# A hybrid decoder block on one core: GpSimd's split residues in instructions of 512 elements a partition

## The chip, the core and the metric

The kernel runs on one core of one Trainium2 chip. The metric is the device time of one execution in microseconds (us). The core's engines are TensorE (PE in the profile, its weight loads PEld), VectorE (DVE), ScalarE (ACT), GpSimd (POOL) and SyncE (SP), which here only starts transfers. They run their own instruction streams and meet through semaphores. PE writes to PSUM, eight banks of 128 partitions by 512 floats; the other data lies in SBUF.

## The reference

One layer on x of 1024 tokens by 1024 channels, float32:

```python
a = rmsnorm(h, ln_mix[i])
z = a @ w_in[i]
q, k, v, g_out, g_lr, u = jnp.split(z, splits, axis=-1)
gk = jax.nn.log_sigmoid((g_lr @ w_gate_lr[i] + b_gate[i]).astype(jnp.float32)) / GLA_GATE_NORM
o = gla_chunked(...)                       # 4 heads, chunked gated linear attention
o = rmsnorm(o, gla_norm[i]).reshape(B, T, GLA_VAL).astype(h.dtype)
o = o * jax.nn.silu(g_out)
y_pool = multiscale_pool(u, w_pool[i], pool_scale[i])   # windows 2, 4, 8, 16
mix = jnp.concatenate([o, y_pool], axis=-1) @ w_out[i]
h = h + mix
f = rmsnorm(h, ln_ffn[i])
h = h + (jax.nn.silu(f @ w_ffn_gate[i]) * (f @ w_ffn_up[i])) @ w_ffn_down[i]
e = rmsnorm(h, ln_ple[i])
h = h + jax.nn.sigmoid(e @ w_ple_gate[i]) * (p[i].astype(h.dtype) @ w_ple_proj[i])
```

and a last rmsnorm.

## The kernel before

Every large product is made of three matmuls on split operands. An operand is rounded to `fp32r` as its `hi` part, and the residue `raw - hi` is its `lo` part; the product is hi·hi + lo·hi + hi·lo (lines 1443 to 1445, 1641 to 1643). Activations have their hi part from ACT and their lo part from DVE. Weights have hi from ACT and lo from GpSimd.

The program has four stages. The **mixer** takes nine blocks of input projection weights, numbered 0 to 8, each of 256 columns (2048 elements a partition) but block 0, which has 1024. Two slots, `w_raw`, `w_hi` and `w_lo` 0 and 1, take even and odd blocks. For block b, ACT's `block_hi(b)` (line 611) rounds `w_raw` to `w_hi` once PE has finished with block b - 2, GpSimd's `lo_half` (line 471) writes `w_lo` in one instruction, and PE waits for `w_lo_ready` before the first of the block's four units. Between units PE does the small products of the attention part ("fills"). Blocks 9 to 12 are the **out projection**: it multiplies `mix_hi` and `mix_lo`, of which the four attention tiles of each half of the tokens are split by ACT and DVE (`mix_lo`, line 1175) and the four pooled tiles by ACT and GpSimd (line 526, one instruction of 4x512 for each half c; PE waits for `y_lo`). The **FFN** is a loop over groups of 256 columns; its weights go through a ring of entries of 512 elements (`r_hi`, `r_lo`, line 534). The **PLE** stage has four gate blocks of 2048 elements (`g_lo`, `gate_lo`, line 573) and projections (`pp_lo`, `p_lo`).

The order on each engine is that of the code. GpSimd's stream in the mixer is: block_lo(0) to block_lo(5), windowed sums 0 and 1 for the pooling, block_lo(6), windowed(2), block_lo(7), windowed(3), block_lo(8), block_lo(9), the two pooled halves, block_lo(10) to (12). DVE's stream has the drains of PSUM and, among them, operations on two tensors of SBUF: `k_scale` (line 1068, 2048 elements) beside block 7's split, `o_scale` (line 1169, four of 512) beside the first pooled half, `o_low` (line 1175, four of 512) beside block 10's, and `e_low` (line 961) beside the PLE operands. PE waits for all four of `o_scale` before its fills "ot" (line 1535), for `o_low` tile by tile in the out projection's units, and for DVE's additions to `h` (line 1324) to have banks back in the last FFN group.

Of the kernel before, what the change touches and what calls it, by code (L numbers as in the profile page):

```python
# [25 lines left out]
F32 = mybir.dt.float32  # L26
F32R = mybir.dt.float32r
U32 = mybir.dt.uint32
ALU = mybir.AluOpType
# [5 lines left out]
KT = D // P  # L35
TC = 512
# [3 lines left out]
HEADS, DK, DV = 4, 64, 128  # L40
# [5 lines left out]
BW = 256  # L46
BT = BW // P
WINDOWS = (2, 4, 8, 16)
NG = len(WINDOWS)
# [12 lines left out]
Z_Q, Z_K, Z_U, Z_G = 0, 2, 8, 12  # L62
# [52 lines left out]
def hybrid_block(nc, x_t, p_t, gains_in, w_in, w_gate_lr, b_gate, w_pool, w_out, w_ffn_gate, w_ffn_up,  # L115
                 w_ffn_down, w_ple_gate, w_ple_proj, consts, out):
    ctx = ExitStack()
    with ctx:
# [4 lines left out]
        def at(name, shape, offset, dt=F32):  # L123
            return nc.alloc_sbuf_tensor_at(name, shape, dt, offset=offset)
# [4 lines left out]
        mix_hi = at("mix_hi", [P, KT, T], A0, F32R)  # L129
        mix_lo = at("mix_lo", [P, KT, T], A0 + 32 * KB, F32R)  # L130
# [17 lines left out]
        g_raw = [at(f"g_raw{s}", [P, KT * BW], A0 + o * KB) for s, o in enumerate((0, 40))]  # L148
        g_hi = [at(f"g_hi{s}", [P, KT * BW], A0 + o * KB, F32R) for s, o in enumerate((8, 24))]
        g_lo = [at(f"g_lo{s}", [P, KT * BW], A0 + o * KB, F32R) for s, o in enumerate((16, 32))]  # L150

        z = at("z", [P, 16, T], B0)
# [25 lines left out]
        w_raw = [at(f"w_raw{s}", [P, KT * BW], o) for s, o in enumerate(slot_at)]  # L178
        w_hi = [at(f"w_hi{s}", [P, KT * BW], o + 8 * KB, F32R) for s, o in enumerate(slot_at)]
        w_lo = [at(f"w_lo{s}", [P, KT * BW], o + 16 * KB, F32R) for s, o in enumerate(slot_at)]  # L180
# [54 lines left out]
        def sem(name):  # L235
            return ctx.enter_context(nc.semaphore(name))
# [32 lines left out]
        w_lo_ready = [sem(f"w_lo_ready{s}") for s in range(2)]  # L269
# [7 lines left out]
        g_lo_ready = [sem(f"g_lo_ready{s}") for s in range(2)]  # L277
# [16 lines left out]
        y_hi, y_lo = sem("y_hi"), sem("y_lo")  # L294
# [28 lines left out]
        def both(c):  # L323
            return slice(c * TC, (c + 1) * TC)
# [143 lines left out]
        def _(pool):  # L468
            def lo_half(s, n, size):
                pool.wait_ge(w_hi_ready[s], n + 1)  # L470
                nc.gpsimd.tensor_tensor(w_lo[s][:, 0:size], w_raw[s][:, 0:size], w_hi[s][:, 0:size].bitcast(F32),  # L471
                                        ALU.subtract).then_inc(w_lo_ready[s], 1)

            nc.gpsimd.memset(ones[:], 1.0).then_inc(ones_ready, 1)
            for r in range(2):
# [28 lines left out]
            def block_lo(b):  # L504
                s, n = slot_of(b)
                lo_half(s, n, KT * (P * BLOCKS_IN[b][1] if b < NB else BW))
# [16 lines left out]
            block_lo(NB)  # L523
            for c in range(NC):
                pool.wait_ge(y_hi, c + 1)
                nc.gpsimd.tensor_tensor(mix_lo[:, HEADS:KT, both(c)], z[:, Z_U:Z_U + NG, both(c)],
                                        mix_hi[:, HEADS:KT, both(c)].bitcast(F32), ALU.subtract).then_inc(y_lo, 1)
            for b in range(NB + 1, NB + 4):
                block_lo(b)

# [39 lines left out]

            def gate_lo(b):
                pool.wait_ge(g_hi_ready[b % 2], b // 2 + 1)
                nc.gpsimd.tensor_tensor(g_lo[b % 2][:], g_raw[b % 2][:], g_hi[b % 2][:].bitcast(F32), ALU.subtract
                                        ).then_inc(g_lo_ready[b % 2], 1)

            def proj_lo(b):
                pool.wait_ge(pp_hi_ready, b + 1)
                nc.gpsimd.tensor_tensor(pp_lo[:], pp_raw[:], pp_hi[:].bitcast(F32), ALU.subtract).then_inc(pp_lo_ready, 1)

            gate_lo(0)  # L580
            proj_lo(0)
            pool.wait_ge(gu_ready, 2 * GROUPS)
# [12 lines left out]
            for b in range(1, 4):  # L595
                gate_lo(b)
                proj_lo(b)
# [1207 lines left out]
```

## Time and profile before

| | |
|---|---|
| time, median of 3 runs | 1188.25 us (1187.63 to 1189.57) |
| the profiled execution | 1186.3 us, span 1184.4 us |
| PE / PEld busy | 1143.8 us (97%) / 946.2 us (80%) |
| DVE, ACT, POOL busy | 648.4, 406.4, 577.7 us |
| mean granted TensorE clock | 0.986 of 2.4 GHz |

The span is what the hardware profiler saw, from the first instruction to the last. Busy times don't add up, since the engines overlap. PE is busy nearly throughout, so a change tells in the time where it makes PE's few idle stretches longer or shorter.

### The profile page before, as it was taken

Reading aid. Unit: us, or ns where it says so; the run is one execution under the profiler, and the core shown is the slowest. Engines: PE = TensorE matmul, PEld = TensorE weight load, DVE = VectorE, ACT = ScalarE, POOL = GpSimd, SP = SyncE. Lnnn points to the kernel's source line nnn. Section 1 sums busy time; section 2 is a strip of 40 time slices with the busy share of each in tenths; the row PEclk is TensorE's granted clock in tenths of the full one; section 3 lists DMA queues with packets and bytes.
Section 4 is the critical chain, followed back from the end, with each engine's and each line's share of the span. In section 5 each row is a group of like instructions: output and inputs, shape, how many; then the busy total and the mean of one; then the engine's idle time right before and its main releaser. Section 6 shows DMA issues by size and latency. Waiting matters only on the chain.

```text
span 1184.4 us, 15018 instructions
## 1 busy us (share of the span) xinstructions
PE 1143.8 (97%) x5592; PEld 946.2 (80%) x5592; DVE 648.4 (55%) x750; ACT 406.4 (34%) x634; POOL 577.7 (49%) x369
## 2 busy tenths in 40 slices
PE   6999999999999989999999999999999999999994
PEld 5788899777788778888888888888888888778883
DVE  6546568538645954545454545454545454784435
ACT  6331112145334543333333333333333332473422
POOL 2111245505114775656565656565656565781103
PEclk9999999999999999999999999999999999999997
DMA  6211100103301111111111111111111110501003
GB/s 236 89 37 36 37 26 13 71 1 120 129 1 36 54 54 54 53 53 53 53 53 53 53 53 53 53 53 53 53 53 53 53 51 15 183 1 45 9 1 142
DMA packets 22694, 67.76 MB, mean 57 GB/s; under 512 B 2417, under 2 KB 3330, under 8 KB 20610
## 3 DMA queue, kind: packets, MB, share of 16 engines
q1 hardware_dynamic: 22658, 67.26, 16.1%
q8 instruction: 25, 0.41, 0.1%
q14 instruction: 11, 0.09, 0.0%
HBM read 63.06 MB, written 4.19 MB: 57 GB/s over the span
## 4 chain that ended last, share of the span: by engine, by line
PE 37%; POOL 30%; issue 23%; DVE 6%; DMA 2%; ACT 2%; POOLq 1%; SPq 0%; DVEq 0%; ACTq 0%
POOL r_lo L534 18%; PE pb L1443 10%; PE pb L1444 10%; PE pb L1445 10%; POOL raw_b L552 4%; POOL raw_a L550 3%; POOL s_sum L545 2%; POOL raw_a L548 2%; PE pb L1570 2%; DVE t_raw L1258 1%; DVE sums L971 1%; PE pb L1554 1%; DMA w_raw<-in_w_in_dram 1%; PE pb L1531 1%; PE pb L1516 1%
## 5 line engine op out<-in xcount | busy, mean ns | idle before, releaser
L471 POOL TENSOR_TENSOR w_lo<-w_raw,w_hi 128x2048 fp32r<-128x2048 f32 (+1 forms) x12 | 56.4, 4702 | 197.1 <-ACT w_hi L611 197.1
L1324 DVE TENSOR_TENSOR h<-h,pb 128x512 f32<-128x512 f32 x176 | 116.9, 682 | 51.9 <-PE pb L1445 50.8
L534 POOL TENSOR_TENSOR r_lo<-raw_b,r_hi 128x512 fp32r<-128x512 f32 x66 | 96.0, 1455 | 100.5 <-ACT r_hi L738 100.5
L1641 PE MATMUL pb<-t_hi,r_hi 128*128 128x512 f32 x352 | 137.5, 391 | 0.0
L1643 PE MATMUL pb<-t_hi,r_lo 128*128 128x512 f32 x352 | 137.0, 389 | 0.0
L1642 PE MATMUL pb<-t_lo,r_hi 128*128 128x512 f32 x352 | 136.9, 389 | 0.0
L534 POOL TENSOR_TENSOR r_lo<-raw_a,r_hi 128x512 fp32r<-128x512 f32 x66 | 89.9, 1363 | 94.0 <-ACT r_hi L738 94.0
L1443 PE MATMUL pb<-gu_hi,r_hi 128*128 128x512 f32 x320 | 124.5, 389 | 0.0
L1444 PE MATMUL pb<-gu_lo,r_hi 128*128 128x512 f32 x320 | 124.5, 389 | 0.0
L1445 PE MATMUL pb<-gu_hi,r_lo 128*128 128x512 f32 x320 | 124.5, 389 | 0.0
L738 ACT CAST r_hi<-raw_b 128x512 fp32r<-128x512 f32 x66 | 41.0, 622 | 203.3 <-POOL raw_b L552 143.9
L1641 PE MATMUL pb<-b_hi,r_hi 128*128 128x512 f32 x264 | 104.2, 395 | 6.0 <-ACT c_s L773 3.5
L1642 PE MATMUL pb<-b_lo,r_hi 128*128 128x512 f32 x264 | 104.1, 394 | 0.0
L1643 PE MATMUL pb<-b_hi,r_lo 128*128 128x512 f32 x264 | 103.9, 394 | 0.0
L1279 DVE TENSOR_TENSOR up_c<-c_s,pb 128x512 f32<-128x512 f32 x40 | 26.6, 686 | 134.3 <-PE pb L1643 80.7
L1443 PE MATMUL pb<-a_hi,w_hi 128*128 128x512 f32 x208 | 86.8, 417 | 10.7 <-POOL w_lo L471 10.7
L755 ACT COPY c_s<-pb 128x512 f32<-128x512 f32 x80 | 47.1, 588 | 121.2 <-PE pb L1643 121.0
L1279 DVE TENSOR_TENSOR gate_c<-c_s,pb 128x512 f32<-128x512 f32 x40 | 26.6, 686 | 108.3 <-PE pb L1643 55.4
L534 POOL TENSOR_TENSOR r_lo<-raw_d,r_hi 128x512 fp32r<-128x512 f32 x44 | 58.5, 1334 | 51.4 <-ACT r_hi L738 51.4
L1445 PE MATMUL pb<-a_hi,w_lo 128*128 128x512 f32 x208 | 83.2, 400 | 0.0
L1444 PE MATMUL pb<-a_lo,w_hi 128*128 128x512 f32 x208 | 83.1, 399 | 0.0
L1641 PEld LDWEIGHTS pb<-t_hi,r_hi 128*128 128x128 f32 x352 | 66.2, 188 | 14.0 <-issue 0.2
(203 smaller groups left out, 2610.8 us busy)
## 6 DMA issues: line engine op xcount, KB each, us to landing
raw_d<-in_w_ffn_down_dram SPq DMA_DIRECT2D x22, 512.0 KB, 3.5
w_raw<-in_w_in_dram SPq DMA_DIRECT2D x8, 1024.0 KB, 5.3
raw_a<-in_w_ffn_gate_dram SPq DMA_DIRECT2D x11, 512.0 KB, 3.4
raw_b<-in_w_ffn_gate_dram SPq DMA_DIRECT2D x11, 512.0 KB, 4.2
raw_a<-in_w_ffn_up_dram SPq DMA_DIRECT2D x11, 512.0 KB, 3.8
raw_b<-in_w_ffn_up_dram SPq DMA_DIRECT2D x11, 512.0 KB, 4.6
h<-in_x_t_dram SPq DMA_DIRECT2D x16, 256.0 KB, 6.5
w_raw<-in_w_out_dram SPq DMA_DIRECT2D x4, 1024.0 KB, 5.8
```

The costliest lines, as they stand in the source:

```text
L471: nc.gpsimd.tensor_tensor(w_lo[s][:, 0:size], w_raw[s][:, 0:size], w_hi[s][:, 0:size].bitcast(F32), ALU.subtract).then_inc(w_lo_ready[s], 1)
L534: nc.gpsimd.tensor_tensor(r_lo[q % RING][:].rearrange("p (k n) -> p k n", k=kts), src, r_hi[q % RING][:].bitcast(F32).rearrange("p (k n) - ...
L552: nc.gpsimd.tensor_tensor(p12, p12, p11, ALU.subtract).then_inc(sum_done, 1)
L755: nc.scalar.copy(dst[:], bank[:]).then_inc(copy_done, 1)
L1279: V.tensor_tensor(dst, copied[:], bank[:], ALU.add).then_inc(c_done, 1)
L1324: V.tensor_tensor(h[:, m, both(c)], h[:, m, both(c)], aux.bank(F_DOWN + n)[:], ALU.add).then_inc(aux.drained, 1)
L1443: M(bank, w_h, x_h, start=start, stop=False)
L1444: M(bank, w_h, x_l, start=False, stop=False)
L1445: return M(bank, w_l, x_h, start=False, stop=stop)
L1641: M(bank[:], wh[:, k, :], x_h[:, k, :], start=start and k == 0, stop=False, skip_group_check=True)
L1642: M(bank[:], wh[:, k, :], x_l[:, k, :], start=False, stop=False, skip_group_check=True)
L1643: i = M(bank[:], wl[:, k, :], x_h[:, k, :], start=False, stop=k == HK - 1, skip_group_check=True)
```

## The change

Each GpSimd split of a whole block is written as instructions of 512 elements a partition (TC = 512): four for a block of 2048, two for block 0. Each pooled half is written as four instructions, one for each tile. The last of a group signals the semaphore that the one instruction signalled, so nothing that waits for it can start earlier in the group. Block 1's half on GpSimd (line 511), the ring's entries, `pp_lo` and `p_lo` stay as they are.

```diff
             def lo_half(s, n, size):
                 pool.wait_ge(w_hi_ready[s], n + 1)
-                nc.gpsimd.tensor_tensor(w_lo[s][:, 0:size], w_raw[s][:, 0:size], w_hi[s][:, 0:size].bitcast(F32),
-                                        ALU.subtract).then_inc(w_lo_ready[s], 1)
+                for p in range(0, size, TC):
+                    i = nc.gpsimd.tensor_tensor(w_lo[s][:, p:p + TC], w_raw[s][:, p:p + TC],
+                                                w_hi[s][:, p:p + TC].bitcast(F32), ALU.subtract)
+                i.then_inc(w_lo_ready[s], 1)
...
             for c in range(NC):
                 pool.wait_ge(y_hi, c + 1)
-                nc.gpsimd.tensor_tensor(mix_lo[:, HEADS:KT, both(c)], z[:, Z_U:Z_U + NG, both(c)],
-                                        mix_hi[:, HEADS:KT, both(c)].bitcast(F32), ALU.subtract).then_inc(y_lo, 1)
+                for g in range(NG):
+                    i = nc.gpsimd.tensor_tensor(mix_lo[:, HEADS + g, both(c)], z[:, Z_U + g, both(c)],
+                                                mix_hi[:, HEADS + g, both(c)].bitcast(F32), ALU.subtract)
+                i.then_inc(y_lo, 1)
...
             def gate_lo(b):
                 pool.wait_ge(g_hi_ready[b % 2], b // 2 + 1)
-                nc.gpsimd.tensor_tensor(g_lo[b % 2][:], g_raw[b % 2][:], g_hi[b % 2][:].bitcast(F32), ALU.subtract
-                                        ).then_inc(g_lo_ready[b % 2], 1)
+                for p in range(0, KT * BW, TC):
+                    i = nc.gpsimd.tensor_tensor(g_lo[b % 2][:, p:p + TC], g_raw[b % 2][:, p:p + TC],
+                                                g_hi[b % 2][:, p:p + TC].bitcast(F32), ALU.subtract)
+                i.then_inc(g_lo_ready[b % 2], 1)
```

On GpSimd, around block 7 (its split is the row with `w_lo1_110`; `head_t` and `window` belong to the windowed sums 2 and 3), the program before has:

```order
L502 TENSOR_TENSOR head_t_148<-window_86,inv_t_147 128x8
L471 TENSOR_TENSOR w_lo1_110<-w_raw1_106,w_hi1_108 128x2048
L496 TENSOR_TENSOR window_86<-z_78 128x1023
L497 COPY window_86<-z_78 128x1
L496 TENSOR_TENSOR window_86<-window_86 128x1022
```

The same place of the changed program:

```order
L504 TENSOR_TENSOR head_t_148<-window_86,inv_t_147 128x8
L472 TENSOR_TENSOR w_lo1_110<-w_raw1_106,w_hi1_108 128x512 x4
L498 TENSOR_TENSOR window_86<-z_78 128x1023
L499 COPY window_86<-z_78 128x1
L498 TENSOR_TENSOR window_86<-window_86 128x1022
```

One row has become four instructions in the same place; nothing has moved past another.

On GpSimd, from block 8 over block 9 and the two pooled halves (`mix_lo`) to blocks 10 and 11, before:

```order
L471 TENSOR_TENSOR w_lo0_109<-w_raw0_105,w_hi0_107 128x2048
L471 TENSOR_TENSOR w_lo1_110<-w_raw1_106,w_hi1_108 128x2048
L526 TENSOR_TENSOR mix_lo_52<-z_78,mix_hi_51 128x4x512 x2
L471 TENSOR_TENSOR w_lo0_109<-w_raw0_105,w_hi0_107 128x2048
L471 TENSOR_TENSOR w_lo1_110<-w_raw1_106,w_hi1_108 128x2048
```

And in the changed program:

```order
L472 TENSOR_TENSOR w_lo0_109<-w_raw0_105,w_hi0_107 128x512 x4
L472 TENSOR_TENSOR w_lo1_110<-w_raw1_106,w_hi1_108 128x512 x4
L529 TENSOR_TENSOR mix_lo_52<-z_78,mix_hi_51 128x512 x8
L472 TENSOR_TENSOR w_lo0_109<-w_raw0_105,w_hi0_107 128x512 x4
L472 TENSOR_TENSOR w_lo1_110<-w_raw1_106,w_hi1_108 128x512 x4
```

Here too only the number of instructions differs: 24 where there were 6 (the row of `mix_lo` stands for 2 before and 8 now).

## Rows read from the trace of the kernel before

**Rows 1.** The page, busy time of each engine and share of the span.
```profile
PE 1143.8 (97%) x5592; PEld 946.2 (80%) x5592; DVE 648.4 (55%) x750; ACT 406.4 (34%) x634; POOL 577.7 (49%) x369
```

**Rows 2.** Waits of PE: us in total, times, longest.
```profile
PE pb L1443 <- POOL w_lo L471: 11.5, 2, 10.7
```

**Rows 3.** Timeline of POOL: start, us, what; the idle time before it in brackets.
```profile
264.36 4.57 POOL L471 TENSOR_TENSOR w_lo<-w_raw,w_hi 128x2048 fp32r<-128x2048 f32 x1 [35.90 <-ACT w_hi L611]
...
359.98 1.29 POOL L534 TENSOR_TENSOR r_lo<-raw_a,r_hi 128x512 fp32r<-128x512 f32 x1 [20.23 <-ACT r_hi L738]
361.23 1.28 POOL L545 TENSOR_TENSOR s_sum<-raw_a,raw_b 128x512 f32<-128x512 f32 x1
```

**Rows 4.** Timeline, 382 to 392, DVE and POOL.
```profile
386.45 1.76 DVE L1258 SCALAR_TENSOR_TENSOR t_raw<-h,gains_all,f 128x512 f32<-128x512 f32 x1
...
385.94 1.73 POOL L534 TENSOR_TENSOR r_lo<-raw_b,r_hi 128x512 fp32r<-128x512 f32 x1
387.63 1.72 POOL L548 TENSOR_TENSOR raw_a<-raw_a 128x512 f32<-128x512 f32 x1
```

**Rows 5.** Timeline around block 6's split, POOL and PE.
```profile
169.37 4.91 POOL L471 TENSOR_TENSOR w_lo<-w_raw,w_hi 128x2048 fp32r<-128x2048 f32 x1 [0.55 <-ACT w_hi L611]
...
174.33 0.39 PE L1443 MATMUL pb<-w_hi,a_hi 128*128 128x256 f32 x1 [0.83 <-POOL w_lo L471]
```

**Rows 6.** Timeline around block 7's split, POOL, DVE and PE.
```profile
201.60 4.63 POOL L471 TENSOR_TENSOR w_lo<-w_raw,w_hi 128x2048 fp32r<-128x2048 f32 x1 [13.27 <-ACT w_hi L611]
206.17 3.96 POOL L496 TENSOR_TENSOR window<-z 128x1023 f32<-128x1023 f32 x1
...
210.34 1.89 POOL L496 TENSOR_TENSOR window<-window 128x1022 f32<-128x1022 f32 x1
...
203.96 4.43 DVE L1068 TENSOR_TENSOR z<-z,scaled 128x2048 f32<-128x2048 f32 x1
...
217.38 1.21 DVE L1153 SCALAR_TENSOR_TENSOR z<-window,z 128x1008 f32<-128x1008 f32 x1 [8.40 <-POOL head_t L502]
...
206.43 0.40 PE L1443 MATMUL pb<-a_hi,w_hi 128*128 128x512 f32 x1
206.66 0.40 PE L1444 MATMUL pb<-a_lo,w_hi 128*128 128x512 f32 x1
```

**Rows 7.** Timeline around the first pooled half, POOL, DVE and PE.
```profile
268.87 4.62 POOL L526 TENSOR_TENSOR mix_lo<-z,mix_hi 128x2048 fp32r<-128x2048 f32 x1
...
269.37 6.47 DVE L1169 TENSOR_TENSOR o_tok<-o_tok,o_stat 128x512 f32<-128x512 f32 x4
...
275.90 1.97 PE L1535 MATMUL pb<-ident,o_tok 128*128 128x128 f32 x16 [2.35 <-DVE o_tok L1169]
```

**Rows 8.** Timeline around block 10's split, DVE, POOL and PE.
```profile
291.96 7.04 DVE L1175 TENSOR_TENSOR mix_lo<-gated,mix_hi 128x512 fp32r<-128x512 f32 x4
...
292.21 5.05 POOL L471 TENSOR_TENSOR w_lo<-w_raw,w_hi 128x2048 fp32r<-128x2048 f32 x1
...
297.86 0.50 PE L1443 MATMUL pb<-mix_hi,w_hi 128*128 128x512 f32 x1 [1.20 <-DVE mix_lo L1175]
```

**Rows 9.** Timeline at the start of the PLE stage, POOL, DVE and PE.
```profile
1022.58 5.13 POOL L573 TENSOR_TENSOR g_lo<-g_raw,g_hi 128x2048 fp32r<-128x2048 f32 x1 [2.86 <-ACT g_hi L882]
...
1028.93 5.19 POOL L585 TENSOR_TENSOR p_lo<-p_raw,p_hi 128x1024 fp32r<-128x1024 f32 x2
...
1029.55 2.32 DVE L961 SCALAR_TENSOR_TENSOR e_lo<-h,gains_all,e_hi 128x512 fp32r<-128x512 f32 x1 [2.20 <-ACT e_hi L626]
...
1032.62 0.47 PE L1443 MATMUL pb<-end_hi,r_hi 128*128 128x512 f32 x1 [0.56 <-DVE h L1324]
```

**Rows 10.** Stretches: us, busy PE PEld DVE ACT POOL, granted clock, DMA share, GB/s.
```profile
396.00:400.00 4.00, 2.76 (x7) 2.19 (x8) 4.00 (x5) 3.27 (x7) 3.95 (x3) 0.67 0.02 4
272.00:276.00 4.00, 1.65 (x8) 1.04 (x7) 4.00 (x5) 0.00 (x0) 1.49 (x1) 1.00 0.73 258
```

**Rows 11.** Timeline of PE, 30 to 33, the row with an idle time.
```profile
32.17 1.12 PE L1481 MATMUL pb<-sums,ones 128*128 128x512 f32 x2 [1.36 <-DVE sums L943]
```

## The prediction

> **What bounds the kernel now.** I read the busy times first: PE is busy 97% of the span and GpSimd 49% [rows 1]. GpSimd's added time matters only where PE, or something PE waits for, stands behind it. So I read PE's waits next, and then the timeline of PE for each wait, with DVE and GpSimd beside it. By name PE waits for a block's split twice, 11.5 us, of which 10.7 is the start of the program [rows 2]; the other is block 6 [rows 5]. Three more waits name DVE, but the rows show DVE itself held up while GpSimd works: at 275.90 [rows 7], at 297.86 [rows 8] and at 1032.62 [rows 9]. The sixth place has no wait at all and is the one to look for: block 7's split ends at 201.60 + 4.63 = 206.23, and PE takes the block up at 206.43, without idling [rows 6]. Its cover is 0.2 us.
>
> **How DVE and GpSimd share.** In [rows 6] DVE's `k_scale` starts at 203.96, in the middle of the split, and lasts 4.43 us; GpSimd's next instruction starts at 206.17 and lasts 3.96 where its like takes 1.89 at 210.34. 
>
> The Trainium skill has this rule under "SBUF — State Buffer", section "Who interferes with whom": the pair of ports that DVE and GpSimd share is held for a whole instruction, and a DVE instruction with two SBUF inputs contends with a GpSimd one that reads SBUF. The trace agrees (the 4.43 and 3.96 us above). By that rule the change cuts both ways: DVE waits for a shorter instruction, and GpSimd's group is open to being interrupted three times.
>
> **The change, part by part.**
>
> *Price of a split alone.* Four instructions take 3 x 1.25 + 1.29 = 5.04 us, against 4.57 for one [rows 3]: 0.47 us more for each of the 11 blocks of 2048, the 2 pooled halves and the 4 gate blocks, and about 0.16 for block 0. That is some 8 us on GpSimd, and it counts only at the places below. Elsewhere PE does not idle, and the split lies ahead of its block by more than the half microsecond.
>
> *Start.* PE starts when block 0's split is done. Two pieces cost 0.16 more, and a DVE `a_lo` gets a turn between them, some 0.6. PE starts up to 0.8 later, but it idles 1.36 us at 32.17 for a chain of DVE that starts with the loads and not with PE [rows 11]. I take 0, bounds 0 and 0.3.
>
> *Block 6.* PE idles 0.83 us for the split [rows 5], so all of the 0.47 is on the path: **+0.5** (bounds 0.4 and 0.6; nothing that PE does next is early enough to take it back, since everything to 275 is released by PE).
>
> *Block 7.* The group starts at 201.60. `k_scale` asks at 203.96, when two pieces are done or nearly so; it gets its turn before the third or the fourth, and GpSimd waits 2.07 us for it. The block is ready at 201.60 + 4.63 + 0.47 + 2.07 = 208.77, and PE starts 0.05 after that, as at block 6 (174.28 to 174.33). Against 206.43 that is **+2.4**. The place of the turn doesn't matter so long as `k_scale` gets in before the last piece. Bounds: +0.3, if it doesn't get in, and 2.6. Behind it on GpSimd stands windowed(3), and DVE waits for that until 217.38 [rows 6]; it used to wait 2.07 us for `k_scale` itself, which is now done before it, so it ends only 0.5 later. PE has moved by 2.4, so this wait stays hidden.
>
> *First pooled half.* `o_scale`'s four instructions ask at 269.37, wait for the half's end (268.87 + 4.62) and end at 275.84, which makes 0.61 each; PE starts at 275.90 after idling 2.35 [rows 7]. Block 9's split now ends near 269.40, so who is first at that moment is open. If DVE is, its fourth ends at 269.40 + 0.61 + 3 x 1.72 = 275.17, 0.7 sooner; if a GpSimd piece is, at 269.36 + 1.10 + 0.61 + 5.16 = 276.23, 0.4 later. A burst of four against four pieces gains nothing from taking turns. I take the middle, **-0.1** (bounds -0.7 and +0.4).
>
> *Block 10.* `o_low`'s first waits for the second pooled half, its second for all of block 10's split: PE idles 1.20 us at 297.86 [rows 8]. Now the half ends near 292.21 + 0.47 = 292.68, the first ends near 293.2, and the others every 1.72 after: 294.9, 296.6, 298.4. PE would come to the second at 296.66 and to the fourth 6 matmuls at 0.23 [rows 6] later, at 298.0, and waits 0.4 there: **-0.8** (bounds -1.2 and -0.3).
>
> *PLE.* `g_lo`(0) ends 0.47 later and pushes `p_lo`(0), a single instruction of 1024, from 1028.93 to 1029.40. DVE's `e_lo` asks at 1029.55 and is behind it as before [rows 9], so DVE's additions to `h`, for which PE idles at 1032.62, all shift: **+0.5** (bounds -0.6, if DVE slips in first, and 0.6). The other gate blocks are split while PE runs without idling: 0.
>
> *Clock.* The granted clock fell to 0.67 of full speed in 396 to 400, around an idle time of PE, and stayed at 1.00 in 272 to 276 with a longer one [rows 10]. The 2.4 us before block 7 are such an idle time. In 396 to 400 the lower level (1.2 GHz) took a third of 4 us of full speed, 1.3 us, and a part of the stretch may lie outside these 4 us. One such stretch, with an even chance: **+0.7** (bounds 0 and 2.0).
>
> The Trainium skill ("TensorE: Matmul & The Clock Gate") says that an idle array drops to 1.2 GHz and needs a busy time to come back, and that this varies from run to run with the chip's own phase. Taken alone the rule makes the new idle time cost more than the rows do; the two rows here show both outcomes, and I keep to them.
>
> Sum: 0 + 0.5 + 2.4 - 0.1 - 0.8 + 0.5 + 0.7 = **+3.2 us**. The profiled execution took 1186.3 us (span 1184.4 and 1.9 around it), which would become 1189.5. It lies 2.0 below the median of the runs, 1188.25; moved to the median, the forecast is **1191.4 us**.
>
> **The rivals.**
>
> *GpSimd keeps the port through its four pieces* and DVE waits for the last. For it: each row of [rows 4] may hold an instruction that waited for something else as well. Against it: 1.72 us for both engines at once. Then block 7 costs 0.3, block 6 0.5, the first pooled half and block 10 0.5 each (as one long instruction of 5.04), PLE 0.5: +2.3, 1190.5 us.
>
> *DVE's queue goes first, not slower.* Once DVE has its turn it runs its whole burst while GpSimd waits. Place: `o_scale` at 269.40 would end at 271.9, before PE is there, and the 2.35 us are gone; `o_low` would end at 295.1, and the 1.20 are gone. With block 6, 7 and PLE at +3.4 and no clock term that makes -0.2, 1188.1 us. It decides if the second `o_scale` follows the first within 0.7 us. Against it: in [rows 4] GpSimd's start every 1.69 us though DVE has more queued.
>
> *Block 7 is not exposed.* If PE comes to block 7 later (a longer stretch at the low clock before 206), or `k_scale` waits out the group, the largest term goes, and the clock's with it: 0.5 + 0.3 - 0.1 - 0.8 + 0.5 = +0.4, 1188.7 us. The cover of 0.2 us says how little lateness of PE it takes to eat part of it, and 2.4 us how much to eat it all.
>
> **How the numbers follow.** Chances: forecast 0.62, GpSimd keeps the port 0.12, DVE first 0.12, block 7 not exposed 0.14. What this measurement can tell from no change is about 0.2%, 2.4 us, so below 1190.6 is "same". The forecast's own range, +1.4 to +5.0, lies above that for four fifths, and the first rival for a third, 0.58 with a little of the others; faster by over 2.4 us needs the DVE-first case with all bounds at their good end, 0.08 with what I have not thought of; same 0.34. The range takes in the rivals but for the lower half of DVE first, and the forecast up to a whole stretch at the lower clock and the upper bounds of two terms: 1188.0 to 1193.8.
>
> **What would show it.** In the changed trace: pieces 1.25 us apart where DVE has no two-input work; block 7's group with one piece of some 3.3 us, its end near 208.8, and a new wait of PE for `w_lo` of over 2 us there; block 6's wait at 1.3; `o_scale`'s four spread over 5.8 us and PE's wait for it within 0.7 of 2.35; PE's wait for `o_low` shorter. It is wrong if `k_scale` lies outside the group, if `o_scale` runs in one go, or if PE starts block 7 unhindered.

## The result, and the profile after

The changed kernel took 1191.45 us (median of 13 runs, 1189.51 to 1194.32) and the kernel before 1188.06 us (13 runs, 1187.05 to 1189.86). The ratio is 1.0029, with a 95% interval of 1.0021 to 1.0038: slower by 3.4 us, 2.5 to 4.5. The forecast was 1191.4, in a range of 1188.0 to 1193.8. In the experiments further down, one execution of the kernel before and one of `b7_512_1536` took over 2960 us; the ratios leave them out.

From the page of the changed kernel: its span, and the busy time of each engine with its share of the span and its number of instructions.

```profile
span 1191.9 us, 15070 instructions
...
PE 1146.7 (96%) x5592; PEld 948.9 (80%) x5592; DVE 640.9 (54%) x750; ACT 406.4 (34%) x634; POOL 592.8 (50%) x421
```

This execution took 1193.67 us, 2.2 above its median; the one shown of before lay 1.8 below its own. So the 7.5 us between the two spans overstate the change, and what follows is read place by place. GpSimd has 52 instructions more and is busy 15.1 us longer against [rows 1], about 8 us by the price of a split and the rest as turns of DVE that now lie inside its groups. DVE is busy 7.5 us less; where the rows below show one of its instructions shortened, it is because it waits less inside its own span (`k_scale`, 2.34 us for 4.43). Neither sum says anything of the time of the kernel: that is in PE's waits (us in total, times, longest):

```profile
PE pb L1449 <- POOL w_lo L472: 16.5, 3, 11.6
...
PE pb L1541 <- DVE o_tok L1175: 2.7, 1, 2.7
...
PE pb L1449 <- DVE h L1330: 1.4, 2, 0.9
...
PE pb L1449 <- DVE end_lo L1326: 0.4, 1, 0.4
PE pb L1449 <- DVE mix_lo L1181: 0.3, 1, 0.3
```

Against [rows 2] PE waits for a block's split three times and not twice. The third is block 7. The timeline there, GpSimd, DVE and PE (start, us):

```profile
203.95 2.55 POOL L472 TENSOR_TENSOR w_lo<-w_raw,w_hi 128x512 fp32r<-128x512 f32 x2 [15.18 <-ACT w_hi L617]
206.47 3.31 POOL L472 TENSOR_TENSOR w_lo<-w_raw,w_hi 128x512 fp32r<-128x512 f32 x1
...
203.95 7.05 POOL L472 TENSOR_TENSOR w_lo<-w_raw,w_hi 128x512 fp32r<-128x512 f32 x4 [15.18 <-ACT w_hi L617]
...
206.32 2.34 DVE L1074 TENSOR_TENSOR z<-z,scaled 128x2048 f32<-128x2048 f32 x1
...
211.06 0.79 PE L1449 MATMUL pb<-a_hi,w_hi 128*128 128x512 f32 x1 [3.62 <-POOL w_lo L472]
```

`k_scale` asks at 206.32 and lasts 2.34, where it lasted 4.43 in [rows 6]: the piece that is running ends at 206.50, and it waits no more than these 0.2 us. GpSimd pays. Its first two pieces take 2.55, the third takes 3.31, since it stands behind `k_scale` for 2 us, and the group 7.05 where it was 4.63. PE idles 3.62 us where it had gone on without a wait.

Not all of the 3.62 us comes from the pieces. In one instruction the group would have ended near 203.95 + 4.63 = 208.6, and PE, whose last matmul ahead of block 7 ends at 207.4, would have idled 1.2 us all the same; the pieces and the turn make the other 2.4. The 1.2 come from where the granted clock was low before this place. Two stretches of the kernel before, then the same two of this one (busy PE, PEld, DVE, ACT, POOL, clock, DMA share, GB/s):

```profile
176.00:180.00 4.00, 4.00 (x36) 4.00 (x35) 4.00 (x4) 0.00 (x0) 2.86 (x2) 1.00 0.55 227
200.00:204.00 4.00, 4.00 (x25) 4.00 (x25) 4.00 (x3) 3.98 (x3) 2.40 (x1) 0.65 0.00 0
...
176.00:180.00 4.00, 4.00 (x23) 4.00 (x23) 4.00 (x5) 0.00 (x0) 2.43 (x1) 0.59 0.75 262
200.00:204.00 4.00, 4.00 (x36) 4.00 (x36) 3.10 (x4) 3.84 (x3) 0.05 (x1) 1.00 0.00 0
```

Before, PE ran at the low clock from about 199.4 to 202.8, when ACT had already begun the work that leads to the split (197.82); that delayed PE and not the split, and PE came to the block just after it was ready. Here the low clock fell some 20 us sooner and delayed the split as well (the group starts 28.8 us after PE's start of block 6, against 27.3), and PE ran at full clock up to block 7. So the cover of 0.2 us that the prediction read from [rows 6] hangs on where a low clock falls. Why it fell in another place is not shown.

Block 6, the first pooled half and the second half with block 10, in this order:

```profile
169.79 5.34 POOL L472 TENSOR_TENSOR w_lo<-w_raw,w_hi 128x512 fp32r<-128x512 f32 x4 [0.54 <-ACT w_hi L617]
...
175.19 0.39 PE L1449 MATMUL pb<-w_hi,a_hi 128*128 128x256 f32 x1 [1.27 <-POOL w_lo L472]
...
276.23 6.33 POOL L529 TENSOR_TENSOR mix_lo<-z,mix_hi 128x512 fp32r<-128x512 f32 x4
...
276.29 6.82 DVE L1175 TENSOR_TENSOR o_tok<-o_tok,o_stat 128x512 f32<-128x512 f32 x4
...
299.25 6.34 DVE L1181 TENSOR_TENSOR mix_lo<-gated,mix_hi 128x512 fp32r<-128x512 f32 x4
...
299.91 6.84 POOL L472 TENSOR_TENSOR w_lo<-w_raw,w_hi 128x512 fp32r<-128x512 f32 x4
...
305.65 0.50 PE L1449 MATMUL pb<-mix_hi,w_hi 128*128 128x512 f32 x1 [0.35 <-DVE mix_lo L1181]
```

PE's wait for block 6 went from 0.83 in [rows 5] to 1.27. At the first pooled half GpSimd's four and DVE's four now cover the same 6 to 7 us, 1.7 for each pair, and DVE's burst is no shorter than the 6.47 of [rows 7]. At block 10 the wait went from 1.20 in [rows 8] to 0.35.

The granted clock around PE's new idle time, in the same columns:

```profile
204.00:208.00 4.00, 3.44 (x29) 3.23 (x27) 4.00 (x3) 2.97 (x2) 4.00 (x3) 1.00 0.01 2
208.00:212.00 4.00, 0.94 (x2) 0.83 (x3) 1.26 (x2) 0.00 (x0) 4.00 (x3) 0.75 0.06 6
212.00:216.00 4.00, 4.00 (x11) 3.05 (x10) 0.00 (x0) 0.00 (x0) 3.84 (x5) 0.50 0.68 256
216.00:220.00 4.00, 4.00 (x21) 3.29 (x20) 0.00 (x0) 0.00 (x0) 3.84 (x5) 0.90 0.02 4
```

PE is idle from 207.4 to 211.1 and works at 1.2 GHz until after 216. In the 8 us from 212 it loses 2.0 + 0.4 = 2.4 us of full speed; the kernel before has 1.00 in all of these stretches.

### The profile page after: what moved, and what is told of

The parts are those of the page before. It is cut to its first block, busy times and chain, and to the rows that moved or that the text cites. A ratio compares the mean times of both kernels' runs of the same rounds, so it can differ in the third digit from the quotient of the medians.

```text
span 1191.9 us, 15070 instructions
## 1 busy us (share of the span) xinstructions
PE 1146.7 (96%) x5592; PEld 948.9 (80%) x5592; DVE 640.9 (54%) x750; ACT 406.4 (34%) x634; POOL 592.8 (50%) x421
## 4 chain that ended last, share of the span: by engine, by line
PE 35%; POOL 31%; issue 24%; DVE 6%; ACT 1%; DMA 1%; POOLq 1%; SPq 0%; DVEq 0%; ACTq 0%
POOL r_lo L538 17%; PE pb L1449 10%; PE pb L1450 10%; PE pb L1451 10%; POOL raw_b L556 4%; POOL raw_a L554 3%; POOL s_sum L549 2%; POOL raw_a L552 2%; PE pb L1576 2%; DVE t_raw L1264 1%; DVE sums L977 1%; PE pb L1560 1%; DMA w_raw<-in_w_in_dram 1%; POOL window L498 1%; PE pb L1537 1%
## 5 line engine op out<-in xcount | busy, mean ns | idle before, releaser
L472 POOL TENSOR_TENSOR w_lo<-w_raw,w_hi 128x512 fp32r<-128x512 f32 x46 | 68.9, 1528 | 195.4 <-ACT w_hi L617 195.4
```

The source lines that it names most:

```text
L472: i = nc.gpsimd.tensor_tensor(w_lo[s][:, p:p + TC], w_raw[s][:, p:p + TC], w_hi[s][:, p:p + TC].bitcast(F32), ALU.subtract)
```

## The experiments

Each was timed beside the kernel before on the same chip, with 10 to 12 executions, the last three kernels with 5. An interval reaches 0.1 to 0.14% (1.1 to 1.6 us) to each side, so effects under 1 us are read from the profiles. All but `all_but_b7` start from the kernel before. `FOUR` stands for cuts at 512, 1024 and 1536 elements.

### Block 7 alone: b7_only

```diff
+            CUTS = {7: FOUR}
```

> Block 7's split alone in four instructions of 512, all else as before. Theory (k_scale gets a turn inside the group): the group lasts about 7.1 us instead of 4.63, PE has a wait for w_lo of 2 us or more before block 7 that it did not have, and the median is 2.4 to 4 us above the kernel before (the upper end if the granted clock falls after the new idle time). Rival (GpSimd keeps the port through its four pieces): the group lasts 5.1 us, no new wait over 0.4 us, at most 0.4 us slower.

Measured: 1191.2 against 1188.47 us, ratio 1.0027 (1.0017 to 1.0036): +3.2 us. One group of the 18 that were cut makes, within the intervals, the whole difference of the changed kernel. GpSimd and PE in its timeline, then two stretches:

```profile
202.04 7.05 POOL L473 TENSOR_TENSOR w_lo<-w_raw,w_hi 128x512 fp32r<-128x512 f32 x4 [13.25 <-ACT w_hi L620]
...
209.15 0.50 PE L1452 MATMUL pb<-a_hi,w_hi 128*128 128x512 f32 x1 [2.10 <-POOL w_lo L473]
...
208.00:212.00 4.00, 2.85 (x8) 2.28 (x9) 0.00 (x0) 0.00 (x0) 3.92 (x4) 0.74 0.49 131
212.00:216.00 4.00, 4.00 (x16) 3.23 (x16) 0.00 (x0) 0.00 (x0) 3.84 (x5) 0.84 0.34 137
```

The group lasts the same 7.05 us. PE starts block 7 at 209.15, 2.7 later than at 206.43; 0.46 of it was there at block 6 already (174.79 against 174.33 in [rows 5]), so the split's own share is 2.3. Behind it the clock is lower for a stretch, (1 - 0.74) x 4 + (1 - 0.84) x 4 = 1.7 us of full speed, where the kernel before has 1.00. That is 4.0 in this one execution, the upper end of what was expected; the median of 3.2 (2.0 to 4.3) is below it and doesn't say in how many executions the clock falls.

### Everything but block 7: all_but_b7

```diff
+            CUTS = {0: (TC,), **{b: FOUR for b in range(2, NB + 4) if b != 7}}
```

with the pooled halves and the gate blocks as in the changed kernel.

> The changed kernel with block 7's split left as one instruction. Theory (block 7 and the low clock behind its new wait are most of the loss): 0.1 to 1.3 us above before, so 2 us or more below the changed kernel; PE takes up block 7 with under 0.5 us of waiting. Rival (the added 0.47 us of every split adds up on the path, block 7 being one of many): 2.5 us above before.

Measured: 1188.7 against 1188.47 us, ratio 1.0000 (0.9988 to 1.0013), which is -1.4 to +1.5 us. The expected 0.1 to 1.3 us above is not contradicted, and the rival's 2.5 is. GpSimd and PE at block 7:

```profile
203.89 4.63 POOL L473 TENSOR_TENSOR w_lo<-w_raw,w_hi 128x2048 fp32r<-128x2048 f32 x1 [15.19 <-ACT w_hi L623]
...
208.70 0.40 PE L1455 MATMUL pb<-a_hi,w_hi 128*128 128x512 f32 x1
```

PE takes block 7 up without a wait. In this execution the clock was low twice on the way there, 0.66 in 176 to 180 as in the changed kernel and 0.83 and 0.75 in 200 to 208, and the second time kept PE back; so this profile alone would not show that an uncut block 7 is covered, but the ratio does show that it costs no 3 us. The other splits together cost and give back about as much, to within that interval.

### Where the boundary lies: b7_512_1536

```diff
+            CUTS = {7: (TC,)}
```

> Block 7's split alone in two instructions, of 512 and then 1536 elements. Theory (what costs is that k_scale asks while a boundary is still ahead): k_scale asks 2.4 us after the group's start, the only boundary lies at 1.25 us, so k_scale waits for the end as before; the group lasts about 4.8 us, the median is within 0.4 us of before. Rival (any second instruction in the group lets DVE in, wherever its boundary lies): the group lasts about 6.9 us and the kernel is 2.2 us slower or more.

Measured: 1188.13 against 1188.47 us, ratio 0.9998 (0.9988 to 1.0008). GpSimd and DVE:

```profile
201.76 4.77 POOL L473 TENSOR_TENSOR w_lo<-w_raw,w_hi 128x512 fp32r<-128x512 f32 x2 [13.26 <-ACT w_hi L620]
206.49 3.94 POOL L499 TENSOR_TENSOR window<-z 128x1023 f32<-128x1023 f32 x1
...
204.10 4.57 DVE L1077 TENSOR_TENSOR z<-z,scaled 128x2048 f32<-128x2048 f32 x1
```

The boundary is at 203.0 and `k_scale` asks at 204.10. It waits out the group, as before, and GpSimd's next instruction waits for it. A second instruction by itself costs 0.14 us (4.77 against 4.63) and no turn; what counts is a boundary that is still ahead when DVE asks.

### The pieces kept, the turn taken away: b7_k_after

```diff
+            CUTS = {7: FOUR}
...
             def k_scale():
                 dve.wait_ge(exp_ready, len(LEVELS) + 1)
+                dve.wait_ge(w_lo_ready[1], 4)
```

> Block 7's split in four instructions, as in b7_only, and DVE's k_scale held back until the split is done. The added instructions stay, the turn of DVE inside the group goes. Theory: the group lasts 5.0 us, PE waits for block 7 at most 0.5 us, the median is 0.0 to 0.5 us above before, so 2 us or more below b7_only. Rival (the loss of b7_only comes from cutting the split as such, or from a clock level that comes with it anyhow): 2 us or more above before.

Measured: 1189.51 against 1188.19 us, ratio 1.0011 (1.0002 to 1.0020).

```profile
201.91 5.05 POOL L473 TENSOR_TENSOR w_lo<-w_raw,w_hi 128x512 fp32r<-128x512 f32 x4 [13.27 <-ACT w_hi L620]
...
207.07 3.89 DVE L1078 TENSOR_TENSOR z<-z,scaled 128x2048 f32<-128x2048 f32 x1 [2.61 <-POOL w_lo L473]
```

The group lasts 5.05 us, which is the price of the cuts alone, and the profile names no wait of PE at block 7; from block 6 to the fills "ot" it takes 276.65 - 174.64 = 102.01 us against 101.57 before. That is the 0.4 of the theory. The median lies 1.3 above, more than the 0.5 expected at most. Its interval (0.2 to 2.4 us) holds both the theory's 0.5 and the rival's 2, so the time by itself does not decide; the profile does, since the group's 2 us and PE's wait are gone. Against `b7_only`, 2 us less was expected and the two ratios give 1.9, with intervals that overlap a little (1.0017 to 1.0020).

### Block 6: b6_only

```diff
+            CUTS = {6: FOUR}
```

> Block 6's split alone in four instructions of 512. Theory: nothing of DVE with two SBUF inputs asks inside the group, so it lasts 0.47 us longer (5.4 with the wait at its start), PE's wait of 0.83 us becomes 1.3, and the median is 0.5 us above before. Rival (there is other work behind that wait which takes the 0.5 back): the wait grows but the time stays within 0.2 us.

Measured: 1190.19 against 1188.86 us, ratio 1.0011 (0.9999 to 1.0022). That is +1.3 us (-0.1 to 2.6). PE's wait is 1.26 us, and the 0.43 is not taken back: the next wait is the same 2.35, and from block 6 to the fills "ot" PE takes 278.25 - 176.68 = 101.57 us, as before. By time alone this is inconclusive; the profile bears the 0.5 out.

### The first pooled half: mix0_only

```diff
-                for g, width in [(0, NG)]:
+                for g, width in [(g, 1) for g in range(NG)] if c == 0 else [(0, NG)]:
```

> Only the first pooled half in four instructions, one for each tile. Theory (strict turns): o_scale's four end with the GpSimd group, about 6.5 us after they start, one each 1.72 us, and PE's wait of 2.35 us stays within 0.3; with block 9's split not lengthened a GpSimd piece is first, so 0.0 to 0.5 us above before. Rival (DVE runs its burst once it has the port): o_scale's four last under 4 us, the wait of PE is gone, 1.5 to 2.4 us below before.

Measured: 1188.68 against 1188.86 us, ratio 1.0000 (0.9992 to 1.0009). The two groups and PE's wait:

```profile
270.48 6.37 POOL L534 TENSOR_TENSOR mix_lo<-z,mix_hi 128x512 fp32r<-128x512 f32 x4
...
270.98 6.42 DVE L1178 TENSOR_TENSOR o_tok<-o_tok,o_stat 128x512 f32<-128x512 f32 x4
...
277.46 1.97 PE L1544 MATMUL pb<-ident,o_tok 128*128 128x128 f32 x16 [2.31 <-DVE o_tok L1178]
```

GpSimd's four took 6.37 and not 5.04, DVE's four 6.42 and not 2.5: both are stretched, and a pair takes 1.6 to 1.7 us. That fits strict turns, and it refutes that DVE runs its burst in one go.

### The second half and block 10: b10_mix1

```diff
+            CUTS = {10: FOUR}
```

and the second pooled half in four.

> Only the second pooled half and block 10's split in four instructions each. Theory (turns of 1.72 us let o_low in): o_low's four, 7.04 us before, last about 6.3 us, PE's wait of 1.20 us falls to 0.4 or less, the median is 0.8 us below before (0.3 to 1.2). Rival (the pieces only add GpSimd time): wait of 1.2 us or more, 0.0 to 0.5 us above before.

Measured: 1187.58 against 1188.47 us, ratio 0.9993 (0.9983 to 1.0003): by time it is not told from no change. `o_low`'s four last 6.35, PE's wait is 0.35. From the fills "ot" to the wait near 392 the profile has 393.43 - 277.79 = 115.64 us, against 392.34 - 275.90 = 116.44 before: 0.8 us shorter in the profiles, as forecast.

### The gate blocks: gates_only, and gate_waits

```diff
+                edges = [0, *FOUR, KT * BW]
```

> Only the four PLE gate blocks' splits in four instructions each. Theory: g_lo(0) ends 0.5 us later and pushes p_lo and with it DVE's e_lo and additions to h; 0.5 us above before (0.0 to 1.0), all of it between 1020 and 1060. The other three gate blocks cost nothing. Rival (DVE slips in ahead of p_lo): 0.3 to 0.6 us below before.

Measured: 1187.44 against 1188.86 us, ratio 0.9992 (0.9982 to 1.0001), which is -2.1 to +0.1 us: not the 0.5 above, and not clearly below. The profiles show why this step was misread. Most profiled kernels whose gate blocks were whole and not made to wait have at this place what `b7_512_1536` has (GpSimd, DVE, PE, and the stretch after):

```profile
1022.32 4.54 POOL L582 TENSOR_TENSOR g_lo<-g_raw,g_hi 128x2048 fp32r<-128x2048 f32 x1 [2.19 <-ACT g_hi L891]
...
1022.42 5.51 DVE L1329 TENSOR_TENSOR end_lo<-gate_c,end_hi 128x1024 fp32r<-128x1024 f32 x1
...
1027.99 0.50 PE L1452 MATMUL pb<-end_hi,r_hi 128*128 128x512 f32 x1 [3.79 <-DVE end_lo L1329]
...
1028.00:1032.00 4.00, 4.00 (x12) 3.14 (x13) 1.82 (x3) 2.38 (x4) 4.00 (x3) 0.65 0.79 315
```

Here `g_lo` comes 0.1 us ahead of DVE's second `end_lo`, DVE waits for all of it, and PE idles 3.79 us. Seven of the eight profiles of such kernels have this wait, with 3.4 to 3.8 us; only the one shown of before, where `end_lo` was 0.57 us ahead, has it not. With the split in four the same meeting is short:

```profile
1022.64 6.03 POOL L584 TENSOR_TENSOR g_lo<-g_raw,g_hi 128x512 fp32r<-128x512 f32 x4 [1.80 <-ACT g_hi L894]
...
1023.12 1.89 DVE L1332 TENSOR_TENSOR end_lo<-gate_c,end_hi 128x1024 fp32r<-128x1024 f32 x1
```

and PE waits 0.21 us for `end_lo`, then 0.50 and 0.88 for `h`. The rival's case shows too: DVE's first `e_lo` starts at 1029.51, ahead of `p_lo` at 1029.89, and lasts 0.96 us, where it stood behind `p_lo` for 2.32 in [rows 9]; the changed kernel has the same order (1035.95 and 1036.36).

What is left of the gain can be read from the timelines of PE, as its wait for `end_lo` before its first matmul on `end_hi` plus the time from there to the start of its last one. With whole gate blocks that is 25.9 to 26.7 us in six of the seven profiles with the wait (28.5 in `yield_two`, with the clock at 0.50 and 0.69 behind it) and 25.6 in the profile of before; with cut ones it is 25.4 in `gates_only` and `all_but_b7` and 25.6 in the changed kernel. So the cuts gain some 0.3 to 1.3 us against the common case and next to nothing against the profile that the prediction was read from. To price the meeting itself I took it away with no cut at all:

```diff
+            pool.wait_ge(gu_lo_ready, 2 * GROUPS)
             gate_lo(0)
```

> No split is cut; GpSimd waits for DVE's second end_lo before the first gate block's split. Theory (in most executions the split and end_lo start within some tenths of a microsecond, and if the split is first DVE waits 4.4 us and PE 3.4 to 3.8 us for end_lo): that wait of PE never shows, but p_lo and the e_lo chain come later by up to 0.6 us, and the median is 0.5 to 2 us below before. Rival (the wait for end_lo is covered by the slower chain of e_lo and h that follows): within 0.5 us of before.

Measured: 1188.03 against 1188.19 us, ratio 0.9997 (0.9988 to 1.0006). The wait for `end_lo` is gone, and waits of 1.14 and 0.87 us for `h` take its place; the same sum is 25.9 us. That favours the rival, though the interval (-1.4 to +0.7 us) doesn't exclude the theory's smaller gains. PE is behind a chain of `e_lo` and additions to `h` here, which takes back most of what it gains ahead of it.

### DVE's bursts left alone: yield_two, yield_three, p_lo_late

```diff
             for c in range(NC):
                 pool.wait_ge(y_hi, c + 1)
+                if c == 0:
+                    pool.wait_ge(o_scaled, 4)
...
             for b in range(NB + 1, NB + 4):
+                if b == NB + 1:
+                    pool.wait_ge(o_lo, 8)
                 block_lo(b)
```

> No split is cut. GpSimd waits for o_scale's first four before the first pooled half, and for o_low's eight before block 10's split, so that the DVE bursts run alone. Theory (PE's waits at 275.90 and 297.86 are DVE held up by one long GpSimd instruction): o_scale's four last 2.5 us, o_low's 2.5 to 2.9, the waits of 2.35 and 1.20 us are gone, the median is 3.0 to 3.7 us below before. Rival (those waits hang on something else as well): less than 1.5 us below before.

Measured: 1185.05 against 1188.86 us, ratio 0.9965 (0.9953 to 0.9978): 4.2 us below before (2.6 to 5.6), where 3.0 to 3.7 was expected. The timeline:

```profile
271.21 2.50 DVE L1182 TENSOR_TENSOR o_tok<-o_tok,o_stat 128x512 f32<-128x512 f32 x4
...
273.85 4.58 POOL L536 TENSOR_TENSOR mix_lo<-z,mix_hi 128x2048 fp32r<-128x2048 f32 x1 [3.11 <-DVE o_tok L1182]
...
291.83 4.71 DVE L1188 TENSOR_TENSOR mix_lo<-gated,mix_hi 128x512 fp32r<-128x512 f32 x4 [0.50 <-ACT mix_hi L727]
...
296.63 4.61 POOL L473 TENSOR_TENSOR w_lo<-w_raw,w_hi 128x2048 fp32r<-128x2048 f32 x1 [2.44 <-DVE mix_lo L1188]
```

`o_scale`'s four take 2.50 us, 0.62 each. PE's waits at both places are gone. `o_low`'s first still meets the end of the second pooled half, hence 4.71 and not the 2.5 to 2.9 expected, which PE doesn't notice.

`yield_three` has the wait of `gate_waits` too.

> No split is cut; the two waits of yield_two and that of gate_waits together. Theory: the gains add, 3.5 to 5 us below before. Rival (gate_waits gives nothing of its own): 3 to 3.9 us below before, as yield_two.

Measured: 1182.72 against 1188.19 us, ratio 0.9957 (0.9943 to 0.9970). It has the lowest time of all, 5.1 us below before (3.6 to 6.8), but its interval overlaps that of `yield_two`, so whether the third wait gives anything stays open.

`p_lo_late` moves `p_lo`'s loop behind that of the additions of squares.

> yield_three, and p_lo's two instructions of 1024 after the sixteen additions of squares instead of ahead of them. Theory (the e_lo chain of DVE is held up 1.6 us twice by p_lo, and PE waits behind it): the e_lo chain starts without those holds, PE's waits for h near 1032 and 1035 are gone, but PE waits up to 2 us for p_lo at the first pair; 0.5 to 2.5 us below yield_three. Rival (p_lo then comes too late and costs all that it gave): within 0.5 us of yield_three.

Measured: 1183.71 against 1188.19 us, ratio 0.9964 (0.9951 to 0.9978), not below `yield_three`, so the expected gain is not there. The waits for `h` are gone, and PE waits 0.76 and 2.06 us in the first pair of the PLE stage. The second of them is a new meeting: DVE's `sums` at 1059.89, 512 elements, lasts 4.71 us beside the second gate block's split, which starts at 1059.48. What was given early is paid back.

## Why the prediction was right, and where it was not

*Price of a split alone, 5.04 against 4.57.* Right: 5.05 in `b7_k_after`, 5.34 - 4.91 = 0.43 more for block 6.

*Start, 0.* PE started 0.9 us later in the profile after (11.57 against 10.67) and had its idle time of 1.37 at 32.61, against 1.36 at 32.17. The later start didn't pass that point whole; the 0.4 that did is no more than the profiles of kernels with block 0 whole show there (32.26 to 32.68). It was not tried by itself.

*Block 6, +0.5.* Shown in profiles, 0.44 after and 0.43 in `b6_only`; too small for the times.

*Block 7, +2.4.* Right in place, mechanism and size: 2.3 in `b7_only`, and 2.4 of the 3.62 in the changed kernel. Four experiments hold it. The loss is there with block 7 alone, gone with all but block 7, and gone when the boundary lies ahead of `k_scale`'s asking; when the order takes the turn away it is gone from the profile and smaller in the times. What the prediction did not see is that its cover of 0.2 us leaned on a low clock (0.65 in 200 to 204) that kept PE back; in the changed kernel's profile the low clock fell elsewhere, and PE idled 1.2 us more.

*First pooled half, -0.1, and block 10, -0.8.* The profiles give 0.0 and -0.8. A burst against a burst gains nothing from turns; a burst against one long instruction gains what the first waiters save.

*PLE, +0.5.* This is the step that failed. "DVE's `e_lo` asks at 1029.55 and is behind it as before" was read from one execution, in which `end_lo` happened to be ahead of `g_lo`. Seven of eight profiles have the other order, in which the cuts shorten a hold of 4.5 us; and with the later `p_lo`, `e_lo` was not behind it but ahead, which the prediction had only as its lower bound. `gates_only` measured -0.9 us (-2.1 to +0.1), and the profiles show that most of the 3.4 to 3.8 us that PE no longer waits is taken back by the chain behind.

*Clock, +0.7.* A lower level followed the new idle time in the profile of both kernels that had it, with 1.7 us lost in `b7_only` and 2.4 in the changed kernel, so in these executions the term was too small by 1.0 to 1.7 us. In the times it is not: block 7 with its clock was put at 3.1 us and measured 3.2 (2.0 to 4.3). Two profiles can't say how often the clock falls.

*The total.* It came out at 3.4 for 3.2. The large part, block 7, was forecast for the right reason. The closeness of the rest is in part luck: everything but block 7 was put at +0.1 and measured 0.0 (-1.4 to +1.5), although the PLE term in it had the wrong sign.

The rival that GpSimd keeps the port falls with 3.31 us for one piece, and the one in which DVE goes first with `mix0_only`. In the third, block 7 was exposed after all, and the condition that it names, a low clock that makes PE late, is what `all_but_b7` shows and the changed kernel's profile lacks.

## What to carry to other kernels

Cutting a long GpSimd instruction doesn't only let VectorE in sooner, it opens the group itself: before cutting, look which engine's result PE waits for first. Where that is GpSimd's, a boundary that is still ahead when VectorE asks can cost one VectorE instruction; here it cost 2.0 us, with a cover of 0.2, and a stretch of low clock behind it. Where that is VectorE's, a wait that puts the GpSimd work after the burst gave 4.2 us, and cutting the same work gave 0.8 in the profiles. A meeting of two engines that one profile decides by half a microsecond has to be looked at in several profiles, and so has a cover of 0.2 us.

## What the runs showed of the hardware

With four instructions of 512 elements on each side, both engines took 6.4 us (`mix0_only`), against 5.05 and 2.50 undisturbed. A single DVE instruction of 2048 elements also got in at the next boundary: GpSimd's third piece waited 2.0 us for `k_scale`. DVE had nothing else with two SBUF inputs behind it, so this place doesn't show who would have been next. The low clock stretches of the mixer lay in different places in like programs: the one of 196 to 208 is in twelve of the fourteen profiles in much the same form, the changed kernel has it in 176 to 180 instead, and `all_but_b7` in both. It came while PE was busy (4.00 of 4 us in 200 to 204 of before). A stretch near 1030 showed in five of the seven profiles in which PE had waited 3.4 us or more for `end_lo` just before, and in none of the other profiles.
